# Attention's mask, lambda, page rows and first bias loaded during the projections; key and value pages signalled apart; store waits moved to attention's end

**Trace summary.** One profiled execution on the slowest core, in us unless ns is written; L12 is line 12 of the kernel. 1 busy time (PEld: TensorE's weight loads), 2 busy tenths in 40 slices (PEclk: granted clock), 3 DMA queues, 4 the chain that ended last, 5 costly groups with the idle time before them and its releaser, 6 DMA issues. The chain is left out here.

```text
span 1906.3 us, 26604 instructions; the slowest of 8 cores (1899.9 to 1906.3 us)
## 1 busy us (share of the span) xinstructions
PE 1737.4 (91%) x11377; PEld 1553.2 (81%) x11377; DVE 724.0 (38%) x1326; ACT 402.9 (21%) x608; POOL 601.9 (32%) x593
## 2 busy tenths in 40 slices
PE   5669989896999999999999999999989999587997
PEld 2435655556999889999999999999989999367997
DVE  7566656652211635131323222232274111372202
ACT  1112322222111551302121212222152000151000
POOL 2066665541333342424232323233431010320000
PEclk8679999998999999999999999999999999787998
DMA  9076767745111102111111111111111021436970
GB/s 241 3 193 173 197 180 199 200 122 159 45 45 45 44 1 67 45 45 45 57 54 46 45 45 45 45 45 45 45 45 33 19 93 45 130 98 201 298 275 12
DMA packets 168232, 179.60 MB, mean 94 GB/s; under 512 B 11553, under 2 KB 151393, under 8 KB 168116
## 3 DMA queue, kind: packets, MB, share of 16 engines
q1 hardware_dynamic: 165380, 170.47, 31.0%
q0 software_dynamic: 2384, 7.21, 1.5%
q10 hardware_dynamic: 352, 0.23, 0.0%
HBM read 171.84 MB, written 1.84 MB: 91 GB/s over the span
## 5 line engine op out<-in xcount | busy, mean ns | idle before, releaser
L905 PE MATMUL ps<-hhi,first_whi 128*128 128x344 f32 x1344 | 435.8, 324 | 12.7 <-DVE first_wlo L890 8.4
L906 PE MATMUL ps<-hhi,first_wlo 128*128 128x344 f32 x1344 | 431.7, 321 | 0.0
L907 PE MATMUL ps<-hlo,first_whi 128*128 128x344 f32 x1344 | 431.6, 321 | 0.0
L905 PEld LDWEIGHTS ps<-hhi,first_whi 128*128 128x128 f32 x1344 | 255.1, 190 | 14.9 <-DVE first_wlo L890 8.8
L906 PEld LDWEIGHTS ps<-hhi,first_wlo 128*128 128x128 f32 x1344 | 254.7, 190 | 0.9 <-issue 0.2
L907 PEld LDWEIGHTS ps<-hlo,first_whi 128*128 128x128 f32 x1344 | 254.8, 190 | 0.0
L905 PE MATMUL ps<-kk,first_whi 128*128 128x344 f32 x768 | 247.1, 322 | 1.7 <-POOL first_wlo L890 1.1
L907 PE MATMUL ps<-kk,first_whi 128*128 128x344 f32 x768 | 245.5, 320 | 0.0
L906 PE MATMUL ps<-kk,first_wlo 128*128 128x344 f32 x768 | 244.3, 318 | 0.0
L890 POOL TENSOR_TENSOR first_wlo<-first_wraw,first_whi 128x2048 fp32r<-128x2048 f32 x26 | 120.3, 4627 | 253.4 <-ACT first_whi L884 253.4
L691 PE MATMUL ps<-wada,sct 128*2 128x256 f32 x768 | 178.6, 392 | 16.4 <-DMA wada<-w_ada_in 16.4
(11 more groups left out here) (417 smaller groups left out, 2439.7 us busy)
## 6 DMA issues: line engine op xcount, KB each, us to landing
wada<-w_ada_in SPq DMA_DIRECT2D x48, 1024.0 KB, 8.4
e_raw<-mlp_w_in SPq DMA_DIRECT2D x32, 1024.0 KB, 15.4
wraw<-mlp_w_in SPq DMA_DIRECT2D x16, 1024.0 KB, 5.8
first_wraw<-mlp_w_in SPq DMA_DIRECT2D x16, 1024.0 KB
wada<-w_ada_kv_in SPq DMA_DIRECT2D x8, 1024.0 KB, 6.4
first_wraw<-w_kv_in SPq DMA_DIRECT2D x6, 1024.0 KB
xnat<-x_prompt_in SPq DMA_DIRECT2D x8, 512.0 KB, 5.7
tz<-low SPq DMA_DIRECT2D x64, 64.0 KB, 2.7
```

The source lines that it names most:

```text
L905: pe.matmul(out, lhs[0], rhs[0], start=first, stop=False)
L906: pe.matmul(out, lhs[1], rhs[0], start=False, stop=False)
L907: return pe.matmul(out, lhs[0], rhs[1], start=False, stop=last)
```

**Timings so far.**

| what | value |
|---|---|
| median of 3 runs | 1912.6 us (1908.23 to 1989.0) |
| the profiled execution's own time | 1908.1 us |
| its span (slowest core) | 1906.3 us |
| PE busy | 1737.4 us (91%) |
| DVE, ACT, POOL busy | 38%, 21%, 32% |
| PE busy in 1640 to 1660 us | 6.36 of 20 us |
| PE busy in 1660 to 1680 us | 12.91 of 20 us |
| PE busy in 1700 to 1720 us | 13.61 of 20 us |

**Reference program.**

```python
def _diff_weights(logits, lam):
    p = jax.nn.softmax(logits, axis=-1)
    return p[:, :, 0] - lam * p[:, :, 1]
...
        logits = jnp.einsum('bqhcd,bkhcd->bhcqk', q_i, k).astype(jnp.float32) * scale
        logits = logits + _rel_bias(rel_bias, q_pos, k_pos)[None, :, None]
        logits = jnp.where(k_pos[None, :] <= q_pos[:, None], logits, NEG_INF)
        w = _diff_weights(logits, lam)
        return jnp.einsum('bhqk,bkhe->bqhe', w.astype(v.dtype), v)
...
            lam = jnp.exp(jnp.sum(lp[0] * lp[1])) - jnp.exp(jnp.sum(lp[2] * lp[3])) + lam_init
            q = (h @ p['attn_w_q'][j]).reshape(nb, t, N_HEADS, 2, HEAD_DIM)
            o = attend(q, k, v, lam)
...
    k_past = cache_k[page_table].reshape(n_seq, -1, N_HEADS, 2, HEAD_DIM)
    v_past = cache_v[page_table].reshape(n_seq, -1, N_HEADS, V_DIM)
```

**Modification.** The mask, page table, lambda's vectors and a selection table are loaded by SyncE among the projections' weights, and the first bias behind the last query slice, into the space of the queries' input. Row numbers, lambda and the masked first bias are computed by VectorE, ScalarE and GpSimd in the projections' block. The waits for the stores and for the 4 rows of new values leave that block: attention's SyncE waits for the stores at its end, TensorE for the new values before it uses them. Key and value gathers have a semaphore each. SyncE, not ScalarE, issues the 16 table loads, behind bias 3. Head 1's logits come behind head 0's weights.

```diff
@@ first_layer_block, SyncE
+            sp.dma_start(m.mask[:], a["c_keymask"][0].partition_broadcast(P)).then_inc(mask_in, 16)
+            sp.dma_start(m.ptab[:], a["page_table"][0].partition_broadcast(P)).then_inc(page_in, 16)
+            sp.dma_start(m.line[:], a["c_line"]).then_inc(page_in, 16)
+            sp.dma_start(m.comp[:], a["c_comp"]).then_inc(once_in, 16)
...
+            sp.dma_start(m.lamv, a["attn_lam"][0].rearrange("a b -> (a b)").partition_broadcast(P)).then_inc(once_in, 16)
...
+            sp.wait_ge(done, end[place["q", QS - 1]])
+            sp.dma_start(m.bias0, bass.AP(fd.tensor, fd.offset, [[1, P], [1, SEQ]])).then_inc(bias_in, 16)
             sp.wait_ge(kv_free, end[SLOTS - 1])
...
-            sp.wait_ge(values_in, 16)
-            sp.wait_ge(m.stored, 64 + 32 + 32)
@@ GpSimd
+            pool.wait_ge(mask_in, 16)
+            pool.wait_ge(bias_in, 16)
+            pool.tensor_tensor(m.bias0, m.bias0, m.mask[:], ALU.add).then_inc(masked, 1)
@@ ScalarE
+            act.wait_ge(lam_sum, 1)
+            act.activation(m.lams[:], m.lams[:], ACT.Exp).then_inc(lam_exp, 1)
@@ VectorE
-            keep(4, len(groups))
+            keep(4, end[place["q", QS - 1]])
+            v.wait_ge(page_in, 32)
+            ch(v.tensor_scalar(m.rowid[:], m.ptab[:], float(PAGE), None, ALU.mult))
+            v.tensor_tensor(m.rowid[:], m.rowid[:], m.line[:], ALU.add).then_inc(rows_ready, 1)
...
+            keep(end[place["q", QS - 1]], len(groups))
@@ attention_block, SyncE
-            load_bias(0)
-            sp.dma_start(mask[:], a["c_keymask"][0].partition_broadcast(P)).then_inc(mask_in, 16)
...
-            for h in range(1, H):
+            for h in range(1, BB + 1):
+                load_bias(h)
+            sp.wait_ge(zeroed, 2)
+            for dst, src in tables:
+                sp.dma_start(dst, src).then_inc(tables_in, 16)
+            for h in range(BB + 1, H):
                 load_bias(h)
...
             sp.wait_ge(wo_in, 16)
+            sp.wait_ge(m.stored, 64 + 32 + 32)
@@ GpSimd
-            pool.wait_ge(mask_in, 16)
-            add_mask(0)
             add_mask(1)
-            pool.wait_ge(rows_ready, 1)
-            gather(kp, ck)
             add_mask(2)
-            gather(vp, cv)
-            for h in range(3, H):
+            gather(kp, ck, keys_in)
+            add_mask(3)
+            add_mask(4)
+            gather(vp, cv, past_in)
+            for h in range(5, H):
                 add_mask(h)
@@ ScalarE
             exps(0)
-            exps(1)
             for h in range(H):
...
+                if h == 0:
+                    exps(1)
                 if h + 2 < H:
                     exps(h + 2)
@@ TensorE
-                pe.wait_ge(pages_in, 16 * 2 * NPG)
+                pe.wait_ge(keys_in, 16 * NPG)
...
                 pe.wait_ge(comb_out, 1)
+                pe.wait_ge(m.values_in, 16)
+                pe.wait_ge(past_in, 16 * NPG)
...
             for h in range(H):
-                if h + 2 < H:
+                if 1 <= h < H - 2:
                     scores(h + 2)
...
                 q.then_inc(wt_done, 1)
+                if h == 0:
+                    scores(2)
@@ VectorE
-            logits(1)
             for h in range(H):
                 weights(h)
+                if h == 0:
+                    logits(1)
```

More of the change, by code:

```diff
@@ L1079, in first_layer_block @@
             S("up"), S("down"), S("relu"), S("free"), S("hid_hi"), S("hid_lo"), S("mlp_sums"), S("gained"))
-        done, kv_free, half_added, values_in = S("done"), S("kv_free"), S("half"), S("values_in")
+        done, kv_free = S("done"), S("kv_free")
+        mask_in, bias_in, once_in, page_in, lam_exp, rows_ready = (
+            S("mask_in"), S("bias_in"), S("once_in"), S("page_in"), S("lam_exp"), S("rows_ready"))
+        lam_sum, masked = S("lam_sum"), S("masked")
         turned, copied = S("turned"), S("copied")
@@ L1166, in _ @@
                 st.load(sp, n, pieces(n))
+            fd = a["s_dist"]
+            sp.dma_start(m.mask[:], a["c_keymask"][0].partition_broadcast(P)).then_inc(mask_in, 16)
+            sp.dma_start(m.ptab[:], a["page_table"][0].partition_broadcast(P)).then_inc(page_in, 16)
+            sp.dma_start(m.line[:], a["c_line"]).then_inc(page_in, 16)
+            sp.dma_start(m.comp[:], a["c_comp"]).then_inc(once_in, 16)
             for n in range(place["v", 0] + 2):
@@ L1172, in _ @@
             sp.dma_start(a["o_k_sample"].rearrange("b t h c d -> (b t) (h c d)"), m.tail[32:32 + ST]).then_inc(m.stored, 16)
+            sp.dma_start(m.lamv, a["attn_lam"][0].rearrange("a b -> (a b)").partition_broadcast(P)).then_inc(once_in, 16)
             for n in range(place["v", 0] + 2, SLOTS):
                 load_projection(n)
+            sp.wait_ge(done, end[place["q", QS - 1]])
+            sp.dma_start(m.bias0, bass.AP(fd.tensor, fd.offset, [[1, P], [1, SEQ]])).then_inc(bias_in, 16)
             sp.wait_ge(kv_free, end[SLOTS - 1])
             row = P - NS
-            sp.dma_start(m.vn, m.v[row:row + ST, TT - 1, :]).then_inc(values_in, 16)
+            sp.dma_start(m.vn, m.v[row:row + ST, TT - 1, :]).then_inc(m.values_in, 16)
             sp.dma_start(a["o_v_sample"].rearrange("b t h e -> (b t) (h e)"), m.v[row:row + ST, TT - 1, :]).then_inc(m.stored, 16)
             sp.dma_start(a["o_v_prompt"][0].rearrange("p h e -> p (h e)"), m.v[:, TT - 2, :]).then_inc(m.stored, 16)
-            sp.wait_ge(values_in, 16)
-            sp.wait_ge(m.stored, 64 + 32 + 32)
         @blk.gpsimd
@@ L1240, in _ @@
                     st.cut_lo(pool, cut_of[n], KV0 + n)
+            pool.wait_ge(mask_in, 16)
+            pool.wait_ge(bias_in, 16)
+            pool.tensor_tensor(m.bias0, m.bias0, m.mask[:], ALU.add).then_inc(masked, 1)
+            pool.wait_ge(masked, 1)
         @blk.scalar
@@ L1320, in _ @@
                     st.cut_hi(act, cut_of[n], done, held_by[cut_of[n] - 2], KV0 + n)
+            act.wait_ge(lam_sum, 1)
+            act.activation(m.lams[:], m.lams[:], ACT.Exp).then_inc(lam_exp, 1)
+            act.wait_ge(lam_exp, 1)
         @blk.vector
@@ L1428, in _ @@
             modulate(v, ch, m, m.oh, 3).then_inc(modulated, 1)
-            keep(4, len(groups))
+            keep(4, end[place["q", QS - 1]])
+            v.wait_ge(page_in, 32)
+            ch(v.tensor_scalar(m.rowid[:], m.ptab[:], float(PAGE), None, ALU.mult))
+            v.tensor_tensor(m.rowid[:], m.rowid[:], m.line[:], ALU.add).then_inc(rows_ready, 1)
+            v.wait_ge(once_in, 32)
+            for k in range(2):
+                vectors = [m.lamv[:, (2 * k + j) * HD:(2 * k + j + 1) * HD] for j in range(2)]
+                ch(v.tensor_tensor_reduce(m.lamt, vectors[0], vectors[1], 1.0, 0.0, ALU.mult, ALU.add, m.lams[:, k:k + 1]))
+            v.sem_inc(lam_sum, 1)
+            keep(end[place["q", QS - 1]], len(groups))
+            v.wait_ge(lam_exp, 1)
+            ch(v.tensor_tensor(m.neglam[:], m.lams[:, 1:2], m.lams[:, 0:1], ALU.subtract))
+            ch(v.tensor_scalar(m.neglam[:], m.neglam[:], -LAM_INIT, None, ALU.add))
+            ch(v.scalar_tensor_tensor(m.rowlam[:], m.comp[:, 1:2], m.neglam[:, 0:1], m.comp[:, 0:1], ALU.mult, ALU.add))
+            v.wait_ge(rows_ready, 1)
         @blk.tensor
@@ L1613, in attention_block @@
         S_AT = H - 3
[L1615 to L1618, removed]
         pastb, newb = sb("pastb", [R, PAST]), sb("newb", [R, ST])
@@ L1624, in attention_block @@
         BB, LB = 3, 3
-        bd = sb("bd", [P, BB, SEQ])
+        bd = [m.bias0, *(sb(f"bd{n}", [P, SEQ])[:] for n in range(1, BB))]
         lg = [[sb(f"lg{s}{k}", [P, SEQ]) for k in range(2)] for s in range(LB)]
@@ L1630, in attention_block @@
         pause, sv = sb("pause", [P, 1]), sb("sv", [P, 2, P])
-        wo_in, mask_in, once_in, tables_in, page_in, pages_in = S("wo_in"), S("mask_in"), S("once_in"), S("tables_in"), S("page_in"), S("pages_in")
+        wo_in, tables_in, keys_in, past_in = S("wo_in"), S("tables_in"), S("keys_in"), S("past_in")
         bd_in = [S(f"bd_in{n}") for n in range(BB)]
-        zeroed, rows_ready, lam_sum, lam_exp = S("zeroed"), S("rows_ready"), S("lam_sum"), S("lam_exp")
+        zeroed = S("zeroed")
         qbd_ready, ktp_done, ktp_out = S("qbd"), S("ktp"), S("ktp_out")
@@ L1644, in attention_block @@
         fd = a["s_dist"]
-        once = [(comp[:], a["c_comp"]), (lamv[:], a["attn_lam"][0].rearrange("a b -> (a b)").partition_broadcast(P))]
         tables = []
@@ L1657, in load_bias @@
                     sp.wait_ge(soft, h - BB + 1)
-                sp.dma_start(bd[:, h % BB], bass.AP(fd.tensor, fd.offset + h * FM, [[1, P], [1, SEQ]])).then_inc(bd_in[h % BB], 16)
-            load_bias(0)
-            sp.dma_start(mask[:], a["c_keymask"][0].partition_broadcast(P)).then_inc(mask_in, 16)
[L1662 to L1665, removed]
-            for h in range(1, H):
+                sp.dma_start(bd[h % BB], bass.AP(fd.tensor, fd.offset + h * FM, [[1, P], [1, SEQ]])).then_inc(bd_in[h % BB], 16)
```

(36 more changed lines are left out.)

**Effect.** Change in run time: -0.64%.

The changed kernel takes 1897.95 us in the median against 1910.82 us before, 12.9 us less; the ratio is 0.9936, with a 95% interval of 0.9921 to 0.9951. The forecast was 1892 us with a range of 1884 to 1902.

What follows compares the result with a forecast made beforehand. The prediction took the stretch from projections to attention's first heads as bound by hand-offs and transfers, not TensorE. It summed 12 + 6 = 18 us off about 1910, giving 1892 us, range 1884 to 1902.

Steps and rivals of the forecast that it cites:

- The seam: Between projections and attention: without SyncE's wait for its last store, scores of head 0 start near 1637, 3.5 us earlier.
- Head 0: Attention's first logits: with mask, row numbers, lambda and bias 0 ready, they wait only for scores, starting near 1641, 14 us earlier.
- Heads 1 to 3: Attention's next heads: at 1648.5, 1654 and 1659.5, as biases 1 and 2 must land and be masked; 12 of 14 us remain.
- The page wait: Head 3 to head 4: TensorE's key page turning also waited for value pages; signalled apart, 6 us go.
- Nothing behind head 4 changes: Later heads and last layer: work behind head 4 stays the same, and the last layer moves as a whole.
- The rival: Transfers bring keys and biases hardly earlier, heads 4 on keep their times, about 1907 us; no chance of its own given.

**Why the prediction was nearly right, and where its sum was off.**

**Main cause.** The kernel is 12.9 us faster mainly because head 0's softmax no longer stands for mask, row numbers, lambda and bias 0: its logits start 7.5 us behind the projections' last copy instead of 21.0 (medians of the eight cores), and of these 13.5 us 9.9 are left at head 7's logits. When the last layer starts the lead is 11.8 us, as attention's end ran at a higher clock. Putting these loads back into attention, with the rest as changed but for the key gathers' place among GpSimd's mask additions, made that stage 92.3 us long (90.9 on the cores whose clock was undisturbed), against 82.1 in the changed kernel and 93.8 before. The early loads don't carry it alone, though: without the other two parts they gave 87.5 us, and store waits and page signals moved without them gave 89.4. At head 7's logits, ahead of the end of attention and its varying clock, the early loads alone are 4.0 us ahead of the kernel before, the other two alone 4.2, all together 9.9.

**The seam: right.** The prediction took 3.5 us for the store waits, from a TensorE that stood 6.61 us ahead of head 0's scores. It was 2.9 us (scores at 3.7 behind the last copy instead of 6.6), and with the waits put back alone the stage grew by 3.4 us (2.5 on undisturbed cores). The missing half microsecond lies behind the last store's issue: about 1 us was counted there for the barrier, and on core 3 it was 1.6, from 1638.44 to 1640.05.

**Head 0: right.** It was to start near 1641 on the core whose last copy was at 1633.9, about 7 us behind it, 14 us earlier; it came at 7.5, 13.5 us earlier.

**Heads 1 to 3: mis-sized by about 2 us.** The prediction counted 7.5, 5.5 and 5.5 us from head to head and 12 us of lead at head 3. The median positions are 9.0, 6.6 and 6.2 us apart, and 10.1 us of lead were left. Two things were missing in the sum. Early on, scores ran at TensorE's lower level: a granted clock of 0.50 (1.2 GHz), 8 matmuls in 3.79 us, where they took 1.99 later, and head 2's logits waited for them. Core 3 of the changed kernel, TensorE, VectorE and the window of these scores (the third number from the end is the granted clock):

```profile
1655.43 3.79 PE L1764 MATMUL ps<-kt,pair 64*128 64x512 f32 x8 [0.56 <-DVE t_nmx L1871]
...
1659.36 0.06 DVE L1866 MEMSET t_pause<- 128x1 f32 x1 [3.99 <-PE ps L1764]
```

```profile
1655.43:1659.22 3.79, 3.78 (x8) 1.19 (x8) 0.00 (x0) 2.76 (x5) 3.04 (x2) 0.50 0.94 362
```

And the first two mask additions, which used to run while VectorE waited or worked on the row numbers, now run beside its small operations for head 0: four tiny query copies took 2.67 us instead of 0.50, a 128 x 2 negation 1.54 instead of 0.17. Without the mask additions head 1 came 7.4 us behind head 0, as counted, so that step's excess is the collision; heads 2 and 3 came 6.4 and 6.3 us apart even so, so theirs is not.

The Trainium skill's page "SBUF — State Buffer", section "Who interferes with whom", says that VectorE and GpSimd share a pair of ports, and that of two operations that want it the one that issues first gets it for the whole instruction and the other blocks. The traces agree, down to operations on two elements per partition: 0.17 us became 1.54 beside a GpSimd addition of about 2.3 that had begun before.

**The page wait: mis-sized, 6 us foreseen, 1.5 found.** The prediction read the 11.9 us from head 3 to head 4 on the slowest core alone and took 6 us of it for the wait for value pages. The other cores before show what it left out. The first turned page of cores 0, 5 and 6 of the kernel before:

```profile
1675.18 0.60 PE L1764 MATMUL ps<-ident,t_kp 128*128 128x128 f32 x4
```

```profile
1674.40 0.66 PE L1764 MATMUL ps<-ident,t_kp 128*128 128x128 f32 x4 [1.05 <-DMA t_vp<-cache_v_in,t_rowid]
```

```profile
1673.07 1.12 PE L1764 MATMUL ps<-ident,t_kp 128*128 128x128 f32 x4 [3.21 <-DMA t_vp<-cache_v_in,t_rowid]
```

Two of the eight cores took about 12 us from head 3 to head 4; the other six took 6.0 to 7.2. By median positions the step went from 7.9 to 6.5 us. On the core that was read it did fall from 11.9 to 6.5, but that core was slowest by little: core 1, with 6.9 us in this step, spanned 1905.8 us against its 1906.3, so 6 us there could not be 6 us of the kernel. Nor was all of it the wait. The stand was 2.85 us; behind it TensorE ran at a granted clock of 0.50, and the 16 matmuls of a head's values took 3.62 us instead of 1.95. Core 4 before, window and TensorE:

```profile
1676.00:1680.00 4.00, 3.97 (x19) 3.98 (x20) 3.95 (x3) 2.82 (x5) 2.65 (x2) 0.50 0.45 133
```

```profile
1676.93 3.62 PE L1754 MATMUL ps<-t_wt,xv 128*128 128x128 f32 x16
...
1685.01 1.95 PE L1754 MATMUL ps<-t_wt,xv 128*128 128x128 f32 x16
```

The new handling of pages still matters: with GpSimd's old order and one wait for all pages in the otherwise changed kernel the stage was 85.9 us (84.3 undisturbed). How much of this is the pages' wait and how much is mask additions that then meet VectorE's weights (one took 6.4 us on four of the eight cores) is not shown.

**"Nothing behind head 4 changes": right on the whole, but by luck: two errors cancel.** From head 4 to head 7 the lead fell from 11.6 to 9.9 us, since mask additions that GpSimd makes behind the value gathers met VectorE's maxima or weights there: weights took 3.40 us instead of 1.28 on core 0.

```profile
1674.06 2.36 POOL L1705 TENSOR_TENSOR oh<-oh,mask 128x1024 f32<-128x1024 f32 x1 [1.01 <-DMA oh<-s_dist]
...
1674.11 3.40 DVE L1879 SCALAR_TENSOR_TENSOR t_lg<-t_lg,t_rec 128x1024 f32<-128x1024 f32 x1
```

With seven mask additions left out, heads 4 to 7 came 5.6 us apart each and head 7 stood 5.5 us earlier. From head 7 to attention's last copy 1.8 us were won back (25.0 instead of 26.8), because four of the eight cores kept the full clock there (1.00) and none before (0.81 to 0.87). The last layer moved as a whole, as foreseen: 175.8 us instead of 176.4.

**The rival fell.** It had the transfers hold heads 4 to 7 where they were, and about 1907 us. Heads 4 to 7 came 9.8 to 11.6 us earlier, and the transfers' share from 1660 to 1680 us on the slowest core was 0.70 where it had been 0.86.

**The sum.** Foreseen were 12 us to head 3 and 6 for the pages, 18 in all. Found were 10.1 to head 3, 1.5 at the pages, 1.7 lost behind head 4, 1.8 won in the tail, and 0.6 in the last layer: 12.3, against 12.9 by the runs' medians. The time, 1897.95 us, lies in the range of 1884 to 1902 though above the 1892 named. The tail's 1.8 us (3.3 by the median of the cores' own tails, 26.7 before and 23.4 after) are the clock's, which the prediction did not count. Without them the time would be 1900 to 1901 by estimate (1897.95 + 1.8 or 3.3), still in the range, though by little: that part of the fit is luck.

What stays open: how much the new order of heads 0 and 1, GpSimd's new order and the place of the sixteen table loads cost or give by themselves wasn't tried. With the loads put back into the changed kernel the stage was 1.9 to 2.9 us longer than with seam and pages alone in the kernel before, and head 7's logits came at 66.0 us against 61.4, so with late loads the rest of the change costs time.

**What to carry to other kernels.**

What can be loaded and computed before a stage opens is worth at most the time by which its first step waits, so look next at what the later steps need: here the early loads alone put head 0 10.7 us ahead and head 7 only 4.0. Before pricing a wait, read it on all cores: a wait of 3 us that two cores of eight show is not worth 6 us to the kernel. When work on GpSimd moves relative to VectorE, count the overlaps that it makes anew.

**What the runs showed that was not expected.**

**Tiny VectorE operations are held up beside GpSimd's additions.** A 128 x 2 negation of 0.17 us took 1.54 us and four 64 x 16 copies 2.67 instead of 0.50 while GpSimd added a mask of 128 x 1,024, so these operations' size did not limit what a collision cost them. Elsewhere in the changed kernel the negation took up to 3.76 us (core 7), and weights of 1.28 us took 6.41 beside two additions in a row where GpSimd had its old order.

**The same tail at two clocks.** From head 7's logits to attention's last copy, core 0 took 26.6 us before and 22.6 in the changed kernel, for the same instructions. Windows of core 0 before, around the stand of 3.62 us in which TensorE waits for head 6's weights behind the sample's softmax (the last columns are the granted clock, the transfers' share and GB/s):

```profile
1698.00:1704.00 6.00, 4.98 (x58) 3.43 (x56) 3.45 (x12) 3.45 (x6) 0.00 (x0) 1.00 0.00 0
1704.00:1708.00 4.00, 1.41 (x7) 1.41 (x8) 3.25 (x10) 0.82 (x2) 0.00 (x0) 0.65 0.00 0
1708.00:1712.00 4.00, 4.00 (x21) 4.00 (x20) 0.00 (x0) 1.01 (x1) 0.00 (x0) 0.50 0.01 4
```

The same stretches of core 0 in the changed kernel:

```profile
1688.00:1694.00 6.00, 5.59 (x60) 3.43 (x56) 3.36 (x10) 4.25 (x8) 0.00 (x0) 1.00 0.00 0
1694.00:1698.00 4.00, 0.78 (x7) 0.79 (x8) 3.82 (x13) 0.82 (x2) 0.00 (x0) 1.00 0.00 0
1698.00:1702.00 4.00, 3.06 (x29) 2.89 (x27) 0.89 (x5) 1.01 (x1) 0.00 (x0) 1.00 0.02 4
```

Before, the granted clock fell from 1.00 (2.4 GHz) to 0.50 (1.2 GHz) behind this stand, and the 16 matmuls of a head's values took 3.62 us; in the changed kernel it stayed at 1.00 across a stand of the same 3.62 us, and they took 1.95. Core 2 of the changed kernel had 0.81 over its tail and took 27.1 us, and the kernel without mask additions had 0.81 on core 7 and 26.6 us. The clock is thus worth 4 us of this tail, core by core; what decides whether it falls here was not settled. Tails of 22.6 us at 1.00 came on four cores of the changed kernel, on none of the kernel before, and on none to three in the other kernels.
